# Sample keys and values loaded apart, and expert rows gathered in 1 KB pieces and turned by VectorE

**Trace summary.** One profiled execution on the slowest core, in us unless ns is written; L12 is line 12 of the kernel. 1 busy time (PEld: TensorE's weight loads), 2 busy tenths in 40 slices (PEclk: granted clock), 3 DMA queues, 4 the chain that ended last, 5 costly groups with the idle time before them and its releaser, 6 DMA issues.

```text
span 1563.4 us, 29314 instructions
## 1 busy us (share of the span) xinstructions
PE 1406.1 (90%) x11986; PEld 671.2 (43%) x11986; DVE 484.7 (31%) x942; ACT 382.7 (24%) x733; POOL 129.3 (8%) x198
## 2 busy tenths in 40 slices
PE   1799778796699999999999999999999999999990
PEld 0596445585343444443434444334434443344330
DVE  0312433364323222232332222323322223232225
ACT  1113332302122222222222222222222222222222
POOL 2205011060000000000000000000000000000003
PEclk8798888797799999999999999999999999999995
DMA  8764253412499999999999999999999999999955
GB/s 307 261 233 160 86 215 150 156 65 108 164 374 389 379 377 371 401 391 381 393 382 385 383 377 397 380 393 387 389 377 380 380 396 379 398 391 376 389 232 207
DMA packets 79277, 497.94 MB, mean 318 GB/s; under 512 B 10661, under 2 KB 11957, under 8 KB 26145
## 3 DMA queue, kind: packets, MB, share of 16 engines
q1 hardware_dynamic: 60336, 437.98, 71.6%
q0 software_dynamic: 11664, 38.77, 8.0%
q10 hardware_dynamic: 7248, 20.82, 3.5%
HBM read 475.20 MB, written 23.25 MB: 319 GB/s over the span
## 4 chain that ended last, share of the span: by engine, by line
PE 87%; DMA 4%; DVE 4%; ACT 2%; issue 2%; POOL 0%; SPq 0%; DVEq 0%; ACTq 0%; POOLq 0%
PE ps L1635 44%; PE ps L1640 21%; PE ps L1322 4%; PE ps L1350 4%; PE ps L1561 3%; DMA ring<-in_ada_w 2%; PE ps L1304 2%; PE ps L1447 1%; PE ps L1620 1%; ACT aT L821 1%; PE ps L1518 1%; DMA lat<-in_cache_lat 1%; PE ps L1622 1%; PE ps L1390 1%; DVE y_got L1255 1%
## 5 line engine op out<-in xcount | busy, mean ns | idle before, releaser
L1635 PE MATMUL ps<-ring,xT 128*32 128x512 f32 x4096 | 537.9, 594 | 0.0
L1640 PE MATMUL ps<-ring,xT 128*32 128x512 f32 x2048 | 315.3, 592 | 0.0
L1635 PEld LDWEIGHTS ps<-ring,xT 128*32 128x32 f32 x4096 | 188.5, 110 | 215.8 <-issue 113.1
L1635 PE MATMUL ps<-ring,aT 128*32 128x512 f32 x2048 | 250.8, 595 | 7.6 <-ACT aT L821 7.6
L1207 DVE TENSOR_SCALAR glu<-ps 64x512 f32<-64x512 f32 x64 | 43.7, 683 | 499.5 <-PE ps L1640 499.5
L1640 PEld LDWEIGHTS ps<-ring,xT 128*32 128x32 f32 x2048 | 100.2, 110 | 125.3 <-issue 74.8
L1640 PE MATMUL ps<-ring,aT 128*32 128x512 f32 x1024 | 139.3, 592 | 0.0
L829 ACT COPY half_a<-ps 64x512 f32<-64x512 f32 x64 | 37.3, 582 | 366.2 <-PE ps L1640 366.2
L1635 PEld LDWEIGHTS ps<-ring,aT 128*32 128x32 f32 x2048 | 69.7, 109 | 112.1 <-issue 76.6
L1238 DVE TENSOR_TENSOR y_blk<-ps,half_y 32x512 f32<-32x512 f32 x32 | 21.8, 682 | 270.1 <-ACT half_y L845 270.1
L577 POOL COPY cur_idx<-slot_tok 96x1 int32 (+1 forms) x33 | 5.9, 180 | 1075.2 <-PE ps L1322 1017.8
(11 more groups left out here) (267 smaller groups left out, 1306.5 us busy)
## 6 DMA issues: line engine op xcount, KB each, us to landing
ring<-in_moe_w SPq DMA_DIRECT2D x384, 1024.0 KB, 7.6
ring<-in_ada_w SPq DMA_DIRECT2D x24, 1024.0 KB, 9.8
y_rows<-y_blk ACTq DMA_DIRECT2D x32, 384.0 KB, 7.0
ring<-in_in_w SPq DMA_DIRECT2D x6, 960.0 KB, 10.5
y_rows<-qabs POOLq DMA_DIRECT2D x15, 384.0 KB, 12.1
latT<-in_cache_lat_t POOLq DMA_DIRECT2D x8, 512.0 KB, 3.7
lat<-in_cache_lat POOLq DMA_DIRECT2D x8, 512.0 KB, 6.1
ring<-in_out_w SPq DMA_DIRECT2D x4, 1024.0 KB, 10.0
```

Source lines behind the costliest of these rows:

```text
L1635: nc.tensor.matmul(main[q * SUB:(q + 1) * SUB, :], srcT[:, kt0 + k, g * SUB:(g + 1) * SUB], w[:, k, c, :], start=False, stop=(last and k = ...
L1640: ins = nc.tensor.matmul(extra[q * SUB:(q + 1) * SUB, :], srcT[:, kt0 + k, MAIN:CAP], w[:, k, c, :], start=(first and k == 1), stop=last)
```

**Old kernel.**

- time, 3 runs: 1561.32 us median (1559.69 to 1564.57)
- the profiled execution: its time, its span: 1565.28 us, 1563.4 us
- TensorE busy, mean granted clock: 90% of the span, 0.945 of full
- attention, about 160 to 320 us: 160 us
- output projection, router, tables, to 402 us: 82 us
- experts, about 410 to 1520 us: 1110 us, 32 blocks
- the experts' results summed, final norm: 43 us
- DMA traffic: 497.94 MB, mean 318 GB/s

**Computes.**

```python
# sample latent attention, 8 samples (b), 8 heads: scores against 512 cached latents
s = einsum('bqhc,bkc->bhqk', q_abs, lat) + einsum('bqhr,bkr->bhqk', q_pe, kpe)
p = softmax(s * MLA_SCALE)
o_lat = einsum('bhqk,bkc->bqhc', p, lat)          # the same latents as values
...
# experts: every token goes to 4 of 32; D = D_FF = 1024, all float32
gu = h[tok] @ w_gate_up[e] + b_gate_up[e]         # 1024 x 2048
y  = clamped_swiglu(gu) @ w_down[e] + b_down[e]   # 1024 x 1024
out = zeros_like(h).at[slot_tok].add(y * slot_w)
```

**Change tried.** It has two parts that share nothing.

**Attention.** `load_keys(b)` loads `latT` and `krT` and waits for the scores of sample b-2, no longer for its values. `load_values(b)` loads `lat` and waits for the values of sample b-2. Each has its own semaphore; `score` waits for the keys, `weigh` for the values. Samples 0 and 1 are loaded as keys, keys, values, values; later the values of b-1 follow the keys of b.

**Experts.** `h_rows` becomes 1536 rows of 1 KB, four for each token, column group p holding columns 32p to 32p+31 of every 128. ScalarE arranges `h` that way with 12 copies before the three stores. A gather of one block is three indirect DMAs, each bringing 32 tokens as 128 pieces of 1 KB, piece p of token s to partition 32p+s. One VectorE transpose of 32x32 blocks over 128x768 then gives `xT`; TensorE's `turn_x` and ScalarE's copies of it are gone. `slot_tok` is made by 12 small VectorE operations where one copy stood.

```diff
+        def load_keys(b):
+            k = b % 2
             if b >= 2:
-                pool.wait_ge(S["pv_done"], SAMPLE_AT[b - 2] + 1)
-            k = b % 2
+                pool.wait_ge(S["scored"], SAMPLE_AT[b - 2] + 1)
...
-                nc.gpsimd.dma_start(dst, src).then_inc(cache_sem[k], 16)
+                nc.gpsimd.dma_start(dst, src).then_inc(key_sem[k], 16)
...
+        def load_values(b):
+            if b >= 2:
+                pool.wait_ge(S["pv_done"], SAMPLE_AT[b - 2] + 1)
+            nc.gpsimd.dma_start(lat[:, b % 2], cache_lat[b]).then_inc(value_sem[b % 2], 16)
...
-                pool.wait_ge(S["xT_filled"], i * 2)
+                pool.wait_ge(S["xT_ready"], i)
...
-                out=x_slots[:, :], out_offset=None, in_=h_rows,
-                in_offset=bass.IndirectOffsetOnAxis(ap=cur_idx[:, 0:1], axis=0)).then_inc(S["gathered"], 16)
+            for g in range(NSUB):
+                nc.gpsimd.indirect_dma_start(
+                    out=x_slots[:, g, :], out_offset=None, in_=h_rows,
+                    in_offset=bass.IndirectOffsetOnAxis(ap=cur_idx[:, g:g + 1], axis=0)).then_inc(S["gathered"], 16)
...
+        def turn_x(i):
+            v.wait_ge(S["gathered"], i * (16 * NSUB) + 16 * NSUB)
+            nc.vector.transpose(xT[:, :, :, :].rearrange("p g k c -> p (g k c)"),
+                                x_slots[:, :, :].rearrange("p g c -> p (g c)")).then_inc(S["xT_ready"], 1)
...
             swiglu(i, 1)
+            v.wait_ge(S["unit_used"], moe_used(i, 7))
+            turn_x(i + 1)
             v.wait_ge(S["bias_done"], i + 1)
...
             products(i, 8, ps[:, 4, :], ps[:, 5, :], aT, True, False)
-            pe.wait_ge(S["gathered"], i * 16 + 32)
-            turn_x(0, 1)
             products(i, 9, ps[:, 4, :], ps[:, 5, :], aT, False, False)
             turn_act(1)
-            pe.wait_ge(S["xT_ready"], i * 2 + 3)
-            turn_x(1, 1)
             pe.wait_ge(S["actT_ready"], i * 2 + 2)
```

More of the change, by code:

```diff
@@ L63 @@
 SUB = 32
+NSUB = 3
+ROW = D // 4
 MAIN = 64
@@ L278, in build @@
     bias_p2 = sb("bias_p2", [NE, 3 * D], BF16, late)
+    h_parts = sb("h_parts", [P, NT, 4, KT, SUB], F32, late)
     late.close()
@@ L295, in build @@
     moe = ExitStack()
[L296 to L297 removed]
+    x_slots = sb("x_slots", [P, NSUB, ROW], F32, moe)
+    xT = sb("xT", [P, NSUB, KT, SUB], F32, moe)
     aT = sb("aT", [P, KT, CAP], F32, moe)
@@ L328, in build @@
     got_sem = [sem(f"got_rows{n}") for n in range(NT * TOPK)]
-    cache_sem = [sem(f"cache_full{s}") for s in range(2)]
+    key_sem = [sem(f"keys_full{s}") for s in range(2)]
+    value_sem = [sem(f"values_full{s}") for s in range(2)]
     early, late_jobs = psum_jobs()
@@ L543, in _ @@
             pool.wait_ge(S["own_ready"], 2 * b + 2)
+        def load_values(b):
+            if b >= 2:
+                pool.wait_ge(S["pv_done"], SAMPLE_AT[b - 2] + 1)
+            nc.gpsimd.dma_start(lat[:, b % 2], cache_lat[b]).then_inc(value_sem[b % 2], 16)
+        load_keys(0)
+        load_keys(1)
+        load_values(0)
+        load_values(1)
+        for b in range(2, NB_DEC):
+            load_keys(b)
+            if b > 2:
+                load_values(b - 1)
             if b == 6:
@@ L573, in gather @@
             if not first:
-                pool.wait_ge(S["gathered"], i * 16)
-                pool.wait_ge(S["xT_filled"], i * 2)
-            col = slot_tok[:, 0:1] if first else slot_tok[:, bass.ds(i, 1)]
+                pool.wait_ge(S["gathered"], i * (16 * NSUB))
+                pool.wait_ge(S["xT_ready"], i)
+            col = slot_tok[:, :, 0] if first else slot_tok[:, :, bass.ds(i, 1)].rearrange("p g n -> p (g n)")
             nc.gpsimd.tensor_copy(cur_idx[:, :], col).then_inc(S["idx_ready"], 1)
@@ L600, in _ @@
         pool.wait_ge(S["out_stored"], 16 * n_out)
-        pool.wait_ge(S["gathered"], (n_ovf + NE + 1) * 16)
+        pool.wait_ge(S["gathered"], (n_ovf + NE + 1) * (16 * NSUB))
     @block.scalar
@@ L805, in _ @@
         for t in range(NT):
-            nc.scalar.dma_start(h_rows[t * P:(t + 1) * P, :], h[:, t, :]).then_inc(S["h_stored"], 16)
+            for p in range(4):
+                nc.scalar.copy(h_parts[:, t, p, :, :], h[:, t, :].rearrange("n (k p c) -> n p k c", k=KT, p=4)[:, p]).then_inc(
+                    S["h_parted"], 1)
+        for t in range(NT):
+            a.wait_ge(S["h_parted"], 4 * (t + 1))
+            nc.scalar.dma_start(h_rows.rearrange("(p n) c -> n p c", p=4)[t * P:(t + 1) * P],
+                                h_parts[:, t, :, :, :].rearrange("n p k c -> n p (k c)")).then_inc(S["h_stored"], 16)
         for t in range(NT):
@@ L1187, in _ @@
         filled(v, "table")
-        nc.vector.tensor_copy(slot_tok[:, :], bank("table")[0:CAP, 0:NBLK]).then_inc(S["v_emptied"], 1)
+        for p in range(4):
+            for g in range(NSUB):
+                last = nc.vector.tensor_scalar(slot_tok[p * SUB:(p + 1) * SUB, g, :], bank("table")[g * SUB:(g + 1) * SUB, 0:NBLK],
+                                               float(p * NT * P), None, ALU.add)
+        last.then_inc(S["v_emptied"], 1)
         v.wait_ge(S["gates_exped"], NT)
@@ L1602, in _ @@
         pe.wait_ge(S["bias_ready"], 1)
[L1603 to L1606, removed]
-            ins.then_inc(S["xT_filled"], 1)
-        pe.wait_ge(S["gathered"], 16)
-        turn_x(0, 1)
-        pe.wait_ge(S["xT_ready"], 1)
-        turn_x(1, 1)
         def bias(main, extra, cols):
@@ L1657, in expert_block @@
                 for j in range(4):
-                    if f == 0 and j % 2 == 0:
-                        pe.wait_ge(S["xT_ready"], i * 2 + j // 2 + 1)
-                    products(i, 4 * f + j, ps[:, f, :], ps[:, 2 + f, :], xT, j == 0, j == 3)
+                    if f == 0 and j == 0:
+                        pe.wait_ge(S["xT_ready"], i + 1)
+                    products(i, 4 * f + j, ps[:, f, :], ps[:, 2 + f, :], x_of, j == 0, j == 3)
                     if (f, j) == (1, 1):
```

41 lines of the change are left out of this document (20 added, 21 removed).

**Predicted.** TensorE was taken to pace the expert blocks with the DMA engines nearly level, and to wait for loads in attention. Attention -35, experts -13, start +2 from the profiled 1565.3 gave 1519.3; against the median 1561.3, 1515 us, range 1499 to 1536.

**After the run.** New time over old: 0.967, so faster.

The changed kernel takes 1509.18 us (median of 4 runs, 1505.66 to 1517.49) against 1561.53 for the kernel before in the same session: a ratio of 0.967, 95% interval 0.9625 to 0.9716, so 52 us faster. The forecast was 1515, range 1499 to 1536. The profiled execution took 1511.72 us with a span of 1509.9.

A forecast was written before the change was run, and what follows sets the result against it.

The forecast's parts named there:

- Attention, -35 us: Attention: earlier keys remove six waits (27.4 us) and slow score products (9.6), less 2 for `ada_w`; range -22 to -37.
- The charge for `ada_w`: Attention: once the key waits go, TensorE waits for `ada_w` loads at `mod_round`; 2 us charged in all.
- Turns off TensorE, 0.78 us a block: Expert blocks: dropping round 0 of `turn_x` saves 0.78 us, round 1 nothing; 25 us if TensorE alone set the pace.
- The DMA engines, 34.4 us: Expert blocks: DMA engines need 34.1 us plus 0.3 for the new gather, so they set the pace; experts gain 13.
- The gather in smaller pieces, +0.3: Expert blocks: 384 pieces of 1 KB cost the DMA engines 0.3 us more per block, between nothing and 3.4.
- The transpose, 1.0 to 2.0 us, covered: Expert blocks: the VectorE transpose takes 1.0 to 2.0 us, with over 5 us of cover before `sel_e` is wanted.
- The start, +2: Start of expert stage: small operations +1.2, two more gathers +2.0 to 2.6, shorter path to first product -1.5; range 0 to +4.
- B: Rival for the expert blocks: TensorE keeps the pace, experts gain 25 us, total 1503; chance 0.20.
- C: Rival for the expert blocks: DMA engines need about 34.67 us with the new gather, experts gain nothing, total 1528; chance 0.20.
- D: Rival for attention: waits only move to the `ada_w` bursts, half the gain (17 us) is left, total 1533; chance 0.10.
- E: Rival for the gather: a 1 KB piece costs nearly what a 4 KB piece does, kernel slower, 1619; chance 0.05.
- A: The forecast itself: attention -35 us, experts paced by the DMA engines -13, total 1515; chance 0.45.

The follow-up runs named there:

- attn_alone: The kernel before with only the attention part of the change (keys and values loaded apart), experts as before: 1528.64 us against 1560.28, ratio 0.979.
- turn_second: The changed kernel with four spare turns of a constant on TensorE behind `turn_act(1)`, where round 1 stood: 1507.33 us, blocks of 34.06 us.
- third_before: The kernel before with a third of each unit's matmuls, all loads, gathers and stores kept: 1488.6 us, blocks of 32.65 us.
- third_after: The changed kernel with a third of each unit's matmuls, all loads, gathers and stores kept: 1428.86 us, blocks of 31.62 us.

**Why the prediction was right, and which steps were not.**

**Attention, -35 us: -35.6, but two sizes were off and cancelled.** The mechanism is as said: no wait ahead of the score products, 2.00 us each, and attn_alone shows that nothing else is in it. The charge for `ada_w` was set at 2 us. The waits are 3.38 + 3.27, of which 2.27 stood there before, and one product is 1.15 us longer: 5.5 us. On the other side more was gained than the 37.0. TensorE's idle time in attention fell by 33.6 - 10.4 = 23.2 us, which is 27.6 with the 4.4 of new waiting added, where 27.4 was counted. But its busy time fell by 122.03 - 109.64 = 12.4 us, 13.5 without the one slow product, where 9.6 was counted from the score products alone: the lower clock had stretched other products too. The two errors, 3.5 and 4 us, cancel, and that is luck. The landings at the earlier trace rows had shown the wait: 4 us for each of the bursts was the bound in the text and 2 in all the choice. For the first burst "2 to 4 us" was worked out and 3.38 measured.

**Turns off TensorE, 0.78 us a block: 0.61.** Round 1 costs nothing, as said: turn_second shows it. Round 0 was mis-sized by 0.17. The 0.78 between the starts held 0.17 us that belong to the bias ahead of unit 8; they moved to `turn_act(1)`, and no term counted them.

**The DMA engines, 34.4 us: this step failed.** The prediction read their need from the busy share: "without the new gather the DMA engines need 34.1 us for a block", and 34.4 with it. With the old gather they need 32.65 (third_before), with the new one 31.6 (third_after), and the share is 1.01 in third_after at 31.6 us as in the changed kernel at 34.06. A share of one did not mean that nothing was left. The floor of 30.8 us at 435 GB/s, in the same paragraph, was much nearer. What follows from the step fell with it: the waits for `ring`, landings near 12 us (7.6 in the page), the 4 us of ring depth. The depth argument was sound where its case exists: in third_after the landings are 13.5 us, as the 12.9 of the text, and TensorE waits.

**The gather in smaller pieces, +0.3: -1.0 where it can be seen.** The bound from below was "nothing", and it was too high. It makes no difference in the changed kernel, whose blocks TensorE paces.

**The transpose, 1.0 to 2.0 us, covered: 0.97, covered.** By the Trainium skill's figure ("VectorE: DVE Perf Modes", The three transpose paths) 1.9 us had been estimated. The trace does not agree with that estimate: 128x768 in f32 took half of it, so the figure for one tile could not be taken six times. The figure itself, for 128x128 in bf16, no run here shows. The estimate from the `lin` row (1.0) came out.

**The start, +2: +1.65.** Twelve small operations take 2.56 us for one of 0.20: +2.4, twice the 1.2 taken and just above its bound of 2.2. The gathers issue 1.3 us apart, +2.6 until the last, as taken. From the landing to the first expert product it is 375.76 - 374.65 = 1.1 us instead of 2.8, -1.65 where -1.5 was taken. The rest was in no term: the last gather, a third as large, starts its reader 374.65 - 371.75 = 2.9 us after its issue, where the one large gather took 406.87 - 402.33 = 4.5, -1.6. So the start came out by an error of +1.2 and one of -1.6.

**The rivals.** The experts went as B (TensorE keeps the pace), with 19.9 us instead of 25, so the time lies between B's 1503 and A's 1515. C fell: blocks shrank, and would have by 2.4 us more. The rule named with it, a limit of some 358 GB/s (the Trainium skill, "DMA: Bandwidth & Descriptors", Where 436 GB/s comes from), does not agree with the runs: whole blocks move 423 GB/s in third_after, with one core at work. D came true to the extent of 5.5 us of its 18. E fell, since the gather in smaller pieces cost less. By terms: -35 -13 +2 was said and -35.6 -19.9 +1.6 came. The mechanism that was given the largest chance for the experts, 0.45, is not what happened; the one given 0.20 is. The measured 1509 lies 6 us from either's time, and the range held both. So the forecast stood because the wrong step was small, not because it was right.

**What to carry to other kernels.**

A busy share of one does not tell how near the DMA engines are to their limit. The rate against the best rate seen, and whether landings grow to the depth of the ring, tell more; a run with most of the matmuls taken out settles it. The cost of a step on TensorE is not its duration but what the next wait leaves of it: the same four turns cost 0.61 us before one unit and nothing behind another, and what fills a wait is free (0.43 us a block for the bias). The distance between two starts can leave out part of a step's cost, which the next break pays; only the period tells it all. After a load is moved earlier, look at the next load in the same stretch. Here it took back 5.5 us, and a change in a table of item numbers made attention 7.7 us shorter; not all of that reached the end.

**What the runs showed of the hardware that was not expected.**

- The DMA engines move 422 to 423 GB/s over whole blocks with the 1 KB gather or none, and 410 with the 4 KB gather, when TensorE does not hold them back. They show a busy share of 1.01 at 400, 410 and 423 GB/s alike.
- A gather of 96 rows of 4 KB cost the engines 1.93 us, of which some 0.7 shows as slower packets of the weights beside it. The same rows as three gathers of 128 pieces of 1 KB cost 0.91, in as many packets. The 4 KB figure rests on a subtraction between two kernels.
- Small operations of VectorE (32 partitions, 48 columns, from PSUM) came every 0.215 us; a transpose of 128x768 f32 in 32x32 blocks took 0.97 us.
- A turn of TensorE came 2.69 to 2.71 us after the start of the unit before it where no bias stood between it and the last turn, 2.88 with one group of bias products, 3.08 with two.
